# An attention bias moved from the matrix engine to VectorE

## The chip, the cores and the metric

The kernel runs on one core of one Trainium2 chip. The metric is the device time of one execution in microseconds (us). Three runs of the kernel before gave a median of 3687.57 us (3686.64 to 3689.46).

Engines are named as the profile names them: PE is the matrix engine TensorE (PEld its weight loads), DVE is VectorE, ACT is ScalarE, POOL is GpSimd, SP issues DMAs. SBUF is the working memory, PSUM the memory that PE writes its results to.

## The reference

The reference is one layer of an encoder on 16 meta tokens and 2048 tokens of width 1024: an input projection, a convolution branch, an attention branch, an output projection, and 32 experts of which each token takes four. The change is in the attention, whose core is, cut:

```python
dist = jnp.abs(qpos[:, :, None] - kpos[:, None, :])
valid = (kpos >= 0)[:, None, :] & (kpos < S)[:, None, :] & (dist <= WINDOW)
alibi = slopes[:, :, None, None, None] * dist.astype(jnp.float32)[None, None]
s_win = jnp.where(valid, s_win - alibi, NEG_INF)
sink_col = jnp.broadcast_to(sink_f[None, :, :, None, None, None], s_win.shape[:-1] + (1,))
p = jax.nn.softmax(jnp.concatenate([s_meta, s_win, sink_col], axis=-1), axis=-1)
```

Queries come in 16 blocks of 128. Each sees 16 meta keys and a band of three blocks (400 keys in all). A score gets a penalty that grows with the distance (a slope for each of 8 heads), and minus 1e30 beyond a distance of 128 or outside the sequence. A learned sink value of each head joins the softmax.

## The kernel before, in words

`build` runs the stages one after the other, with a barrier of all engines between them: `project`, `attend`, `conv_norm`, `route`, `plan`, `experts`. Each stage is written by hand, engine by engine: the order of an engine's instructions is the order of the code, and the engines wait for each other by counting semaphores.

In `attend` the work is cut into 64 units (16 blocks of queries, 4 units each). A unit is one pair of heads, i being the unit's number within its block (0 to 3); both heads together have 128 x 800 scores. The function `units` (line 678) lays out the tasks of an engine: in step s the engine does each task for unit s minus the task's lag. The first 8 and the last 8 steps are written out (static steps); the 48 steps between are a loop of 6 rounds of 8 steps, in which waits and addresses are worked out from the loop's register.

- PE, step s: `score(s)` (line 764) into one of two pairs of PSUM banks of `s_ps`, chosen by i; then `value(s-3)` (line 796), the product of probabilities and values; then `turn(s-2)` (line 784), the transposes of the probabilities. In `score`, line 771 multiplies queries by keys, and line 775 adds the bias by multiplying an identity matrix with a stored bias tile, into the same banks. In blocks 0 and 15 line 781 adds a second tile with minus 1e30 for the keys outside the sequence.
- DVE, step s: `soft(s)` (line 874): the maximum of the scores from PSUM (line 877, "the reduce") and its negative (line 883, `neg_top`); then `invert(s-2)` (line 891); then `convolve(s)` (line 901), two multiply-adds of the convolution branch (line 191), which run here to fill DVE; then `store(s-5)` in every second step (line 898).
- ACT, step s: `exps(s-1)` (line 825), two exponentials from PSUM; `spread_inverse(s-4)`; `copies(s-2)` (line 838), the transposed probabilities from PSUM to SBUF.
- POOL: small sums for the sink, and in `ahead` (line 745) the copies for the next block: queries and keys in units with i = 1 (lines 720 and 721), values in units with i = 3 (line 726).

Before the first unit DVE builds the distances and the bias tiles (lines 860 to 872), while POOL stages block 0 and fills three tiles for later stages (lines 732 to 735). PE waits for the bias (line 818).

## Time and profile before

| | |
|---|---|
| median of three runs | 3687.57 us |
| the profiled execution, its own time | 3688.14 us |
| its span, first to last instruction | 3685.6 us |
| attention, from PE's first product to DVE's last store | 519.5 to 772.9 us of the span |
| PE busy | 3495.2 us (95%) |
| DVE busy | 2333.9 us (63%) |
| ACT busy | 1543.0 us (42%) |
| POOL busy | 807.0 us (22%) |

The span leaves 2.5 us of the execution's own time outside it. A timeline row gives the start, the length, the engine, the line, the operation, what it writes and reads, and how many instructions were merged into the row; in brackets the idle time of the engine just before it and what ended it. The length recorded of a DVE instruction overlaps the next one's by a little. Matmul ends are modelled, so PE's slots are read from start to start.

### The profile page before, as it was taken

The numbers are of one execution on the slowest core, as the hardware profiler recorded it, in microseconds if no ns is written. First come the engines' busy times: TensorE is split into PE (matmuls) and PEld (weight loads), VectorE is DVE, ScalarE is ACT, GpSimd is POOL, SyncE is SP. The second block draws the span as 40 slices with busy tenths as digits, with TensorE's granted clock in tenths as the row PEclk, the third lists the DMA queues.
The fourth block names the chain that finished last, engine by engine and source line by source line (L and its number), as shares of the span: only waits on it lengthen the run. The fifth ranks groups of instructions, "written<-read, shape, count | busy, mean of one in ns | idle before, by whom it ended". The sixth has DMA issues, their size and how long they took to land.

```text
span 3685.6 us, 62478 instructions
## 1 busy us (share of the span) xinstructions
PE 3495.2 (95%) x22114; PEld 3055.6 (83%) x22114; DVE 2333.9 (63%) x3458; ACT 1543.0 (42%) x2160; POOL 807.0 (22%) x772
## 2 busy tenths in 40 slices
PE   7989979977993999999999999999999999999998
PEld 5766756645772999999999999999999999999997
DVE  2799986654554555555555565566567666676675
ACT  2222226663442333334444444444444445445454
POOL 0000012222221222222222222222222222222222
PEclk7999989988995999999999999999999999999999
DMA  3000000012223455555566666566766767777666
GB/s 111 23 19 17 6 24 0 0 49 72 92 100 117 143 150 158 163 162 173 172 184 185 183 190 188 175 208 203 227 202 209 227 217 221 212 228 224 204 216 200
DMA packets 385138, 539.45 MB, mean 146 GB/s; under 512 B 22210, under 2 KB 288451, under 8 KB 384996
## 3 DMA queue, kind: packets, MB, share of 16 engines
q1 hardware_dynamic: 356372, 454.56, 37.4%
q0 software_dynamic: 25712, 82.50, 9.8%
q8 instruction: 75, 1.23, 0.1%
q10 hardware_dynamic: 2944, 0.88, 0.1%
q14 instruction: 35, 0.29, 0.0%
HBM read 478.48 MB, written 59.38 MB: 146 GB/s over the span
## 4 chain that ended last, share of the span: by engine, by line
PE 67%; DMA 0%; DVE 0%; issue 0%; ACT 0%; SPq 0%; ACTq 0%
PE experts_gu_ps L1862 14%; PE experts_gu_ps L1861 14%; PE experts_gu_ps L1863 14%; PE experts_dn_ps L1877 8%; PE experts_dn_ps L1875 8%; PE experts_dn_ps L1876 8%; PE experts_xt_ps L1840 2%; DMA experts_raw<-in_w_gate_up 0%; DVE experts_wl L1909 0%; ACT experts_wh L1777 0%; DVE experts_xl L1917 0%; ACT experts_xh L1783 0%; SPq L1678 0%; SPq L1570 0%; SPq L1574 0%
## 5 line engine op out<-in xcount | busy, mean ns | idle before, releaser
L1861 PE MATMUL experts_gu_ps<-experts_xh,experts_wh 128*128 128x256 f32 (+12 forms) x4096 | 1185.9, 290 | 8.1 <-issue 6.5
L1862 PE MATMUL experts_gu_ps<-experts_xl,experts_wh 128*128 128x256 f32 (+12 forms) x4096 | 1186.4, 290 | 0.2 <-issue 0.2
L1863 PE MATMUL experts_gu_ps<-experts_xh,experts_wl 128*128 128x256 f32 (+12 forms) x4096 | 1185.5, 289 | 0.0
L1909 DVE TENSOR_TENSOR experts_wl<-experts_raw,experts_wh 128x2048 fp32r<-128x2048 f32 x388 | 1011.7, 2614 | 201.3 <-ACT experts_wh L1777 201.3
L1861 PEld LDWEIGHTS experts_gu_ps<-experts_xh,experts_wh 128*128 128x128 f32 x4096 | 779.5, 190 | 10.9 <-issue 9.9
L1862 PEld LDWEIGHTS experts_gu_ps<-experts_xl,experts_wh 128*128 128x128 f32 x4096 | 779.9, 190 | 1.4 <-issue 0.3
L1863 PEld LDWEIGHTS experts_gu_ps<-experts_xh,experts_wl 128*128 128x128 f32 x4096 | 779.6, 190 | 0.3 <-issue 0.3
L1777 ACT ACTIVATE experts_wh<-experts_raw 128x2048 fp32r<-128x2048 f32 x388 | 740.4, 1908 | 18.5 <-DMA experts_raw<-in_w_gate_up 18.0
L1942 DVE TENSOR_SCALAR experts_g_act<-experts_gu_ps,bias_gu 128x256 f32<-128x256 f32 (+1 forms) x256 | 137.9, 539 | 642.4 <-PE experts_gu_ps L1863 642.4
L1875 PE MATMUL experts_dn_ps<-experts_wh,experts_ah 128*128 128x512 f32 x1232 | 491.4, 399 | 0.0
L1877 PE MATMUL experts_dn_ps<-experts_wh,experts_al 128*128 128x512 f32 x1232 | 481.8, 391 | 0.0
L1805 ACT ACTIVATE experts_sg<-experts_g_act 128x256 f32<-128x256 f32 (+1 forms) x256 | 118.2, 462 | 867.4 <-DVE experts_g_act L1942 867.4
L1876 PE MATMUL experts_dn_ps<-experts_wl,experts_ah 128*128 128x512 f32 x1232 | 480.1, 390 | 0.0
L1727 POOL TENSOR_TENSOR experts_sg<-experts_g_act,experts_sg 128x256 f32<-128x256 f32 (+1 forms) x256 | 245.8, 960 | 927.8 <-ACT experts_sg L1805 803.7
L191 DVE SCALAR_TENSOR_TENSOR conv<-hc,taps,conv (+2 forms) x960 | 400.9, 491 | 5.5 <-issue 1.2
L1752 POOL DMA_INDIRECT out<-experts_y_rows,experts_kept x77 | 122.2, 1587 | 818.3 <-ACT experts_y_rows L1822 799.4
L1877 PEld LDWEIGHTS experts_dn_ps<-experts_wh,experts_al 128*128 128x128 f32 x1232 | 231.1, 188 | 50.1
L1876 PEld LDWEIGHTS experts_dn_ps<-experts_wl,experts_ah 128*128 128x128 f32 x1232 | 231.8, 188 | 45.5
L1875 PEld LDWEIGHTS experts_dn_ps<-experts_wh,experts_ah 128*128 128x128 f32 x1232 | 231.5, 188 | 44.4
L1822 ACT ACTIVATE experts_y_rows<-experts_dn_ps,experts_kept 128x512 f32<-128x512 f32 x154 | 106.1, 689 | 384.7 <-PE experts_dn_ps L1877 384.7
L459 PE MATMUL project_u_ps<-project_xT,project_w_in 128*128 128x256 f32 (+1 forms) x1152 | 249.3, 374 | 0.0
L459 PEld LDWEIGHTS project_u_ps<-project_xT,project_w_in 128*128 128x128 f32 x1152 | 215.3, 200 | 25.0
(230 smaller groups left out, 3688.3 us busy)
## 6 DMA issues: line engine op xcount, KB each, us to landing
experts_raw<-in_w_gate_up SPq DMA_DIRECT2D x520, 512.0 KB, 4.4
experts_raw<-in_w_down SPq DMA_DIRECT2D x256, 512.0 KB, 4.7
project_x_rows<-in_x SPq DMA_DIRECT2D x16, 512.0 KB, 3.5
route_x_t<-in_x SPq DMA_DIRECT2D x16, 512.0 KB, 3.9
hn_rows<-route_hn SPq DMA_DIRECT2D x16, 512.0 KB, 2.8
out<-route_h2b SPq DMA_DIRECT2D x16, 512.0 KB, 2.9
project_w_in<-in_w_in SPq DMA_DIRECT2D x8, 896.0 KB, 12.2
conv_norm_w_raw<-in_w_out SPq DMA_DIRECT2D x2, 1024.0 KB, 11.1
```

The costliest lines, as they stand in the source:

```text
L191: return k.nc.vector.scalar_tensor_tensor(out=k.conv[:, c, ds(first, width)], in0=k.hc[:, c, ds(first + (1 + t), width)], scalar=k.taps[:, ...
L459: mm = nc.tensor.matmul(u_ps[:, c, half, 0:cols], w_in[:, kk, first:first + P], xT[par][:, kk, 0:cols], start=kk == 0, stop=kk == KD - 1)
L1727: pool.tensor_tensor(sg[f % 2][:, 0:width], g_act[f % 2][:, 0:width], sg[f % 2][:, 0:width], ALU.mult).then_inc(gs_ready, 1)
L1777: nc.scalar.activation(wh[c % 3][:, part * 4:part * 4 + 4, :], raw[of][:, :, :], ACT.Copy) \
L1861: nc.tensor.matmul(o, h[:, kk, at], xh[:, kk, 0:width], start=kk == 0, stop=False)
L1862: nc.tensor.matmul(o, h[:, kk, at], xl[:, kk, 0:width], start=False, stop=False)
L1863: mm = nc.tensor.matmul(o, lo[:, kk, at], xh[:, kk, 0:width], start=False, stop=kk == KD - 1)
L1875: nc.tensor.matmul(o, ah[:, f, at], h[:, f, :], start=f == 0, stop=False)
L1876: nc.tensor.matmul(o, ah[:, f, at], lo[:, f, :], start=False, stop=False)
L1877: mm = nc.tensor.matmul(o, al[:, f, at], h[:, f, :], start=False, stop=f == F - 1)
L1909: nc.vector.tensor_tensor(wl[c % 3][:, ks, :], raw[(2 * c + part) % 3][:, :, :], wh[c % 3][:, ks, :].bitcast(F32), ALU.subtract) \
L1942: nc.vector.tensor_scalar(g_act[f % 2][:, 0:width], gu_ps[:, f % 2, 0, 0:width], bias_gu[:, f, ds(e, 1)], LIMIT, ALU.add, ALU.min) \
```

## The change

The bias tiles are now ordinary float tiles, the identity and edge tiles go, and PE's `score` is the product of queries and keys alone. In `soft` DVE first adds the bias tile to the scores from PSUM, into one of two SBUF tiles `scores`, in one operation per unit (both heads); in blocks 0 and 15 it then writes minus 1e30 over the 128 keys outside the sequence; the reduce and ACT's exponentials read the SBUF tile. PE's `score` waits for the add of two units earlier (`scores_taken`), where it waited for the exponentials (`exp_done`); the add waits for the exponentials of two units earlier, and the reduce for the add.

```diff
-        bias = sb("bias", [P, N_Q, KEYS], F32R)
-        edge = sb("edge", [P, P], F32R)
-        ident = sb("ident_r", [P, P], F32R)
+        bias = sb("bias", [P, N_Q, KEYS])
+        scores = two("scores", [P, N_KV, KEYS])
...
-                    wait(pe, exp_done, u - 1)
-                    at = [s_ps[:, i % 2 * N_KV + g, :] for g in range(N_KV)]
+                    wait(pe, scores_taken, u - 1)
                     for g in range(N_KV):
-                        nc.tensor.matmul(at[g][:, 0:KEYS], q_block[bp][half[g], i, :], k_band[bp][half[g], :],
-                                         start=True, stop=False)
-                    outer = isinstance(b, int) and b in (0, BLOCKS - 1)
-                    for g in range(N_KV):
-                        mm = nc.tensor.matmul(at[g][:, 0:KEYS], ident[:, :], bias[:, g * GROUP + i, :],
-                                              start=False, stop=not outer)
-                    if outer:
-
-                        cut = META if b == 0 else META + 2 * P
-                        for g in range(N_KV):
-                            mm = nc.tensor.matmul(at[g][:, cut:cut + P], ident[:, :], edge[:, :], start=False, stop=True)
+                        mm = nc.tensor.matmul(s_ps[:, i % 2 * N_KV + g, 0:KEYS], q_block[bp][half[g], i, :],
+                                              k_band[bp][half[g], :], start=True, stop=True)
                     mm.then_inc(scores_ready, 1)
...
-                pe.wait_ge(bias_made, 1)
...
-                        ins = nc.scalar.activation(probs[:, i, g, :], s_ps[:, i % 2 * N_KV + g, 0:KEYS], ACT.Exp,
+                        ins = nc.scalar.activation(probs[:, i, g, :], scores[i % 2][:, g, :], ACT.Exp,
...
-                nc.vector.tensor_scalar(edge[:, :], dist[:, 0:P], 0.0, NEG, ALU.mult, ALU.add)
-                nc.vector.tensor_copy(ident[:, :], k.ident[:, :])
...
-                ins.then_inc(bias_made, 1)
+                setup.after(ins)
...
-                    nc.vector.tensor_reduce(top[:, i, :], s_ps[:, i % 2 * N_KV:i % 2 * N_KV + N_KV, 0:KEYS], AX_X,
-                                            ALU.max).then_inc(top_ready, 1)
+                    wait(dve, exp_done, u - 1)
+                    nc.vector.tensor_tensor(scores[i % 2][:, :, :], s_ps[:, i % 2 * N_KV:i % 2 * N_KV + N_KV, 0:KEYS],
+                                            bias[:, :, :].rearrange("p (g i) n -> p i g n", g=N_KV)[:, i, :, :],
+                                            ALU.add).then_inc(scores_taken, 1)
+                    dve.wait_ge(scores_taken, u + 1)
+                    if isinstance(b, int) and b in (0, BLOCKS - 1):
+
+                        cut = META if b == 0 else META + 2 * P
+                        setup.after(nc.vector.memset(scores[i % 2][:, :, cut:cut + P], NEG))
+                    nc.vector.tensor_reduce(top[:, i, :], scores[i % 2][:, :, :], AX_X, ALU.max).then_inc(top_ready, 1)
```

How the instructions stand on DVE, for a unit with i = 3 in the loop, with the semaphores that each waits for. Before:

```order
L877 TENSOR_REDUCE attend_top<-attend_s_ps 128x2 [waits attend_scores_ready]
L883 SCALAR_TENSOR_TENSOR attend_neg_top<-attend_top,attend_neg_sink 128x2 [waits attend_top_ready,attend_exp_done,attend_gap_ready]
L891 RECIPROCAL attend_inverse<-attend_total 128x2 [waits attend_o_ready,attend_total_ready]
L910 REGISTER_ALU
L191 ISA [waits attend_conv_step]
L191 SCALAR_TENSOR_TENSOR conv<-hc,taps,conv 128x272
L910 REGISTER_ALU
L191 ISA [waits attend_conv_step]
L191 SCALAR_TENSOR_TENSOR conv<-hc,taps,conv 128x272
L876 REGISTER_ALU
```

The same unit on DVE now:

```order
L864 TENSOR_TENSOR attend_scores<-attend_s_ps,attend_bias 128x800 [waits attend_exp_done,attend_scores_ready]
L872 TENSOR_REDUCE attend_top<-attend_scores 128x2 [waits attend_scores_taken]
L877 SCALAR_TENSOR_TENSOR attend_neg_top<-attend_top,attend_neg_sink 128x2 [waits attend_top_ready,attend_exp_done,attend_gap_ready]
L885 RECIPROCAL attend_inverse<-attend_total 128x2 [waits attend_o_ready,attend_total_ready]
L904 REGISTER_ALU
L191 ISA [waits attend_conv_step]
L191 SCALAR_TENSOR_TENSOR conv<-hc,taps,conv 128x272
L904 REGISTER_ALU
L191 ISA [waits attend_conv_step]
L191 SCALAR_TENSOR_TENSOR conv<-hc,taps,conv 128x272
L862 REGISTER_ALU
```

One operation stands ahead of the reduce, and the reduce now waits for the result of the operation just in front of it; the rest keeps its order.

On PE, one step of the loop from `score` to the first transposes. Before:

```order
L771 MATMUL attend_s_ps<-attend_k_band,attend_q_block 128x400 [waits attend_exp_done]
L771 MATMUL attend_s_ps<-attend_k_band,attend_q_block 128x400
L775 MATMUL attend_s_ps<-attend_bias,attend_ident_r 128x400 x2
L802 REGISTER_ALU
L805 MATMUL attend_o_ps<-ident,attend_inverse 64x128 [waits attend_inverse_ready]
```

And now:

```order
L769 MATMUL attend_s_ps<-attend_k_band,attend_q_block 128x400 [waits attend_scores_taken]
L769 MATMUL attend_s_ps<-attend_k_band,attend_q_block 128x400
L791 REGISTER_ALU
L794 MATMUL attend_o_ps<-ident,attend_inverse 64x128 [waits attend_inverse_ready]
```

The bias products are gone, and the first product waits for a count that DVE raises instead of one that ACT raised.

## Rows read from the trace of the kernel before

**Rows 1.** Timeline, PE, one step of the loop (start us, length us, engine, line).
```profile
563.16 0.94 PE L771 MATMUL attend_s_ps<-attend_k_band,attend_q_block 64*128 64x400 f32 x4
564.03 0.63 PE L775 MATMUL attend_s_ps<-attend_bias,attend_ident_r 128*128 128x400 f32 x2
564.60 0.44 PE L805 MATMUL attend_o_ps<-ident,attend_inverse 128*64 128x128 f32 x4
...
567.01 0.94 PE L771 MATMUL attend_s_ps<-attend_k_band,attend_q_block 64*128 64x400 f32 x4
```

**Rows 2.** Groups by line, DVE, 550 to 740 us: count, busy, mean ns, idle.
```profile
L877 DVE TENSOR_REDUCE attend_top<-attend_s_ps 128x2 f32<-128x800 f32 x50 | 49.6, 992 | 54.4 <-PE attend_s_ps L775 54.4
```

**Rows 3.** Timeline, DVE and POOL, two units of the loop (i = 1, 2).
```profile
568.55 0.99 DVE L877 TENSOR_REDUCE attend_top<-attend_s_ps 128x2 f32<-128x800 f32 x1 [1.07 <-PE attend_s_ps L775]
569.68 0.16 DVE L883 SCALAR_TENSOR_TENSOR attend_neg_top<-attend_top,attend_neg_sink 128x2 f32<-128x2 f32 x1
569.79 0.17 DVE L891 RECIPROCAL attend_inverse<-attend_total 128x2 f32<-128x2 f32 x1
...
570.03 1.27 DVE L191 SCALAR_TENSOR_TENSOR conv<-hc,taps,conv 128x272 f32<-128x272 f32 x2
570.11 0.90 POOL L720 COPY attend_q_block<-qT 128x512 f32 x1
...
573.87 0.93 DVE L191 SCALAR_TENSOR_TENSOR conv<-hc,taps,conv 128x272 f32<-128x272 f32 x2
...
574.73 0.41 DVE L898 TENSOR_TENSOR qT<-attend_o_ps,attend_wide 128x256 f32 x1
```

**Rows 4.** Timeline, DVE, a static step (unit 4), and the start of the convolution.
```profile
523.70 1.41 DVE L185 TENSOR_SCALAR conv<-hc,taps,tap_bias 128x272 f32<-128x272 f32 x4
...
535.07 0.16 DVE L883 SCALAR_TENSOR_TENSOR attend_neg_top<-attend_top,attend_neg_sink 128x2 f32<-128x2 f32 x1
535.15 0.16 DVE L891 RECIPROCAL attend_inverse<-attend_total 128x2 f32<-128x2 f32 x1
...
535.23 0.90 DVE L191 SCALAR_TENSOR_TENSOR conv<-hc,taps,conv 128x272 f32<-128x272 f32 x2
```

**Rows 5.** By line, DVE: lengths in ns, least/median/most.
```profile
L534 DVE TENSOR_TENSOR project_qk_rows<-project_q_ps,project_small x16: 691/691/692, 81.0 to 488.2; 128x512 f32<-128x512 f32 x16
...
L1069 DVE TENSOR_TENSOR conv<-conv,conv_norm_mean_ps x4: 2275/2284/2289, 779.0 to 810.9; 128x2048 f32<-128x2048 f32 x4
```

**Rows 6.** By line, DVE: lengths while POOL is at work too.
```profile
L1917 DVE TENSOR_TENSOR experts_xl<-experts_xt_ps,experts_xh x160: 679/692/696, 1186.7 to 3663.8; 128x512 fp32r<-128x512 f32 x160
...
L1909 DVE TENSOR_TENSOR experts_wl<-experts_raw,experts_wh x388: 2279/2294/3672, 1171.6 to 3676.4; 128x2048 fp32r<-128x2048 f32 x194
```

**Rows 7.** Groups by line and form, DVE: a memset.
```profile
L1928 DVE MEMSET experts_dn_ps<- 128x1024 f32 x1 | 0.9, 912 | 0.2 <-issue 0.2
```

**Rows 8.** Timeline, POOL, DVE and PE, from the set-up to the first product.
```profile
512.37 0.41 DVE L863 TENSOR_SCALAR attend_edge<-attend_dist 128x128 fp32r<-128x128 f32 x1
512.70 2.47 DVE L864 CAST attend_ident_r<-ident 128x128 fp32r<-128x128 f32 x1
...
514.14 0.95 POOL L735 MEMSET attend_zeros<- 128x1024 f32 x1
...
515.42 3.97 DVE L868 SCALAR_TENSOR_TENSOR attend_bias<-attend_dist,attend_far 128x400 fp32r<-128x400 f32 x8
...
519.49 1.71 PE L771 MATMUL attend_s_ps<-attend_k_band,attend_q_block 64*128 64x400 f32 x4 [15.41 <-DVE attend_bias L868]
```

**Rows 9.** Timeline, DVE, the last reduce and the last store.
```profile
761.48 0.99 DVE L877 TENSOR_REDUCE attend_top<-attend_s_ps 128x2 f32<-128x800 f32 x1 [2.30 <-PE attend_s_ps L781]
...
772.48 0.42 DVE L898 TENSOR_TENSOR qT<-attend_o_ps,attend_wide 128x256 f32<-128x256 f32 x1 [4.08 <-ACT attend_wide L851]
```

**Rows 10.** Busy time by stretch: PE, PEld, DVE, ACT, POOL, clock, DMA.
```profile
763.00:773.00 10.00, 7.73 (x84) 5.41 (x82) 1.50 (x5) 5.16 (x13) 0.39 (x3) 1.00 0.01 2
800.00:830.00 30.00, 11.82 (x32) 5.18 (x32) 20.61 (x8) 22.77 (x25) 18.39 (x16) 0.69 0.00 0
```

More of the change, by code:

```diff
@@ L646, in attend @@
         dist_made = sem("dist_made")
-        bias_made = sem("bias_made")
         sink_loaded = sem("sink_loaded")
@@ L652, in attend @@
         scores_ready = sem("scores_ready")
+        scores_taken = sem("scores_taken")
         top_ready = sem("top_ready")
```

## The prediction, made before the changed kernel ran

> **What bounds the kernel now.** The page's slices show PE busy nearly throughout; the change touches only the attention, 519.5 to 772.9 us, so I read that stretch. First the timeline of PE in the loop [rows 1]: a step lasts from one first product to the next, 567.01 - 563.16 = 3.85 us. Its slots, start to start, are 0.87 us for queries by keys, 0.57 us for the bias products (564.60 - 564.03), and 2.41 us for the values and transposes (567.01 - 564.60). They fill the step: PE sets the pace. Next, the wait that answers to it: DVE's reduce waits for PE's bias products 54.4 us in 50 units, 1.09 us each [rows 2]. The reader is to see in this that DVE has about 1.1 us to spare in a unit, no more. Then DVE's own timeline [rows 3], for the work of a unit without that wait.
>
> From start to start, DVE takes 1.13 us from the reduce to neg_top (0.99 us of work and 0.14 us until its own result is there), 0.11 us to the reciprocal, 0.24 us to the convolution. In the unit with i = 1 the two multiply-adds take 1.27 us, as POOL's copy of the queries runs beside them; with i = 2 they take 0.86 us (574.73 - 573.87) and the store 0.41 us more [rows 3]. So both kinds of unit occupy DVE for the same 2.75 us, of 3.85 us. The stretched pair comes in every odd unit: with i = 3 it is the copy of the values.
>
> **What goes from PE.** In 64 units the bias products, 0.57 us each [rows 1], and in blocks 0 and 15 the edge products. PE's step becomes 3.85 - 0.57 = 3.28 us. If PE stayed the bound that would be worth 36 us.
>
> **What comes to DVE.** One add of 800 elements a unit, one operand in PSUM, one in SBUF. The trace has that kind at 512 elements, 691 ns, and at 2048 elements, 2284 ns [rows 5]; on the line between them 800 elements take 691 + 288 x 1.037 = 990 ns. The reduce must then wait for the add as neg_top does for the reduce: 0.14 us. Together 1.13 us, against 1.09 us of idle time. The reduce now reads SBUF; I take its length as unchanged (0.99 us, [rows 2]), between nothing and 0.1 us either way.
>
> A DVE instruction that waits for nothing starts 0.08 us before the recorded end of the one in front (535.15 against 535.07 + 0.16 [rows 4]). So a unit in the loop takes 1.13 (add) + 1.13 + 0.11 + 0.24 + 1.27 - 0.08 = 3.80 us, odd or even. DVE becomes the bound, with PE at 3.28 us behind it: 0.05 us less per unit than now, 2 us in the 48 units of the loop. The gain of PE is thus nearly all covered by the cost on DVE.
>
> Queued behind the add's new wait (for the exponentials of two units earlier) is all of DVE, but that wait should be met early: ACT starts them from neg_top, and the add stands more than a whole unit behind that neg_top. The reduce's wait for the add is the 0.14 us above. PE's wait for the add of two units earlier is met one unit ahead. The ACT edit (SBUF as source) lies on an engine that the page has busy 42% of the span, beside PE and DVE; I cost it at nothing. Without that cover, up to 0.1 us on each of two exponentials would fall on the last unit alone.
>
> **The port that DVE and POOL share.** An operation of two SBUF operands is stretched at times: 2279 to 3672 ns for the same 2048 columns. One with a PSUM operand is not: 160 of them lie within 679 and 696 ns [rows 6]. The add is of the second kind, so POOL's copies should not hold it; bounds: nothing, or at the most the rest of a copy that runs into the next unit, some 0.4 us in every fourth unit (5 us in all).
>
> **Start.** The two removed operations (0.41 and 2.47 us [rows 8]) stood beside the last far tile, while POOL filled three tiles until 514.14 + 0.95 = 515.09 us; the bias tiles began at 515.42 and took 3.97 us. PE's first scores no longer wait for them. If the far tile gets its turn where the edge tile did (by 512.9 us), the first add starts at 513.0 + 3.97 + 0.4 for the sink and two waits = 517.4 us; if DVE is held until POOL has done, at 519.6 us. I take the middle, 518.5 us. The trace shows a copy held through all three of POOL's operations [rows 8]. The Trainium skill (SBUF — State Buffer, section "SBUF: two separate sides") says that a DVE operation with two SBUF inputs competes for the shared ports only with a GpSimd operation that reads SBUF; the three fills read none, so by that rule the bias tiles run beside them and the early end, 517.4 us, holds: 1.1 us less than the sum below.
>
> **The sum, along DVE.** The fill of minus 1e30 (256 elements) in blocks 0 and 15 has no row; between 0.16 us, the shortest operation [rows 4], and 0.91 us for 1024 elements [rows 7], I take 0.3 us, and 0.14 us until it is seen.
>
> - Unit 0: 1.13 + 0.44 + 1.13 + 0.08 + 1.33 (four starts of the convolution, 1.41 - 0.08) + 0.82 (the pair in a static step, 0.90 - 0.08 [rows 4]) = 4.93 us. Units 1 to 3, the last two with a reciprocal (0.08): 3.60 + 3.68 + 3.68 us. Together 15.9 us.
> - Units 4 to 7 and 56 to 59, static: 1.13 + 1.13 + 0.08 + 0.08 + 0.82 = 3.24 us, plus 0.33 us where a store stands: 13.3 and 13.6 us.
> - Units 8 to 55: 48 x 3.80 = 182.4 us.
> - Units 60 to 62, without convolution, need under 3.28 us of DVE; there PE bounds: 9.8 us.
>
> The last add starts at 518.5 + 15.9 + 13.3 + 182.4 + 13.6 + 9.8 = 753.5 us. Before, 11.42 us passed from the last reduce's start to the end at 772.48 + 0.42 = 772.90 us [rows 9]; now the add and the fill stand ahead (1.57 us), and PE has done the values and transposes of that step (2.41 us) beside them: 10.6 us. The end of the stage is 764.1 us, 8.8 us earlier. All later stages stay as they are. The profiled execution took 3688.1 us, 0.6 us above the median of three; 3688.1 - 8.8 = 3679.3, and less that 0.6 gives about 3679 us. What this measurement can tell from no change is about 0.2%, 7.4 us: faster means under 3680.2 us, slower over 3695.0 us.
>
> **Rivals.**
> - *PE stays the bound.* The add would have to vanish in idle time: 0.57 x 64 = 36 us less, 3651 us. Rows 1 speak for it, the 1.09 us of rows 2 against it: the add and its wait are larger. 3%.
> - *The stretched pairs come loose.* With DVE and POOL shifted against each other, POOL's copy may fall beside the add, and the odd units take 0.4 us less: 24 x 0.4 = 10 us more gained, 3669 us. Against it: POOL's copies are released by neg_top, as now, so they meet the same pair. 11%.
> - *Each instruction costs its dispatch when DVE never rests.* In the loop 0.24 us pass from the reciprocal to the convolution where the static step has 0.08 us [rows 3, 4]; if the add and the reduce each pay that 0.16 us, a unit takes 4.12 us: 48 x 0.32 = 15 us more than forecast, 3694 us. Against: the instruction in front of each is long enough to hide it. 11%.
> - *PE's clock falls: slower.* PE now rests 0.5 us in every step. Beside long pauses the granted clock was 0.69 (800 to 830 us, PE busy 11.8 us of 30); in the tail of the attention, with PE busy 7.7 us of 10, it stayed at 1.00 [rows 10]. At the low level, 1.2 GHz, the four score products took 1.71 us where at 2.4 GHz they take 0.94 us [rows 8, 1], 1.82 times. PE's step would be 3.28 x 1.82 = 6.0 us, and 60 units at 2.15 us more than now give 3816 us. It decides as soon as PE's step passes DVE's 3.80 us, that is, when the low level holds in over a fifth of the steps. The Trainium skill (TensorE: Matmul & The Clock Gate, section "A second HAM failure mode") tells of a kernel whose short pauses between groups of matmuls made the clock swing; that would be this case. The tail in rows 10 speaks against it. 5%.
>
> **How the numbers follow.** The forecast, DVE as the bound at about 3.80 us, has 70%; its own range is 3673 to 3686 us (0.1 us a unit in 48 units is 5 us, the start 1.1 us, the fills and the tail 2 us). Some 40 of the 70 lie under 3680.2 us. With the two faster rivals, 54% for faster; 30 of the forecast and 7 of the dispatch rival, 37% for within 0.2%; 9% for slower. The range from 3668 to 3692 us takes in the loose pairs and most of the dispatch rival and leaves out PE as the bound and the clock.
>
> **What would show it.** Right: a PE row of the score product idle for DVE's add in nearly every unit; no idle time before the add; an add of 0.99 us; 3.8 us from add to add in the loop; the store's end near 764 us. Wrong: idle time of DVE before the add (PE or ACT is the bound), a pair of multiply-adds under 1.0 us in odd units, gaps of over 0.2 us ahead of the add or the reduce, or a granted clock under 0.9 in the stretch.

## The result

| | before | changed kernel |
|---|---|---|
| time, median (runs) | 3687.36 us (4: 3686.64 to 3689.46) | 3666.55 us (4: 3662.52 to 3669.15) |
| profiled execution, its span | 3688.1, 3685.6 us | 3664.2, 3662.4 us |
| first DVE operation of the attention | 510.4 us | 506.5 us |
| end of the attention's last store | 772.9 us | 755.8 us |
| attention, from the one to the other | 262.6 us | 249.2 us |
| from there to the first operation of the experts | 389.9 us | 391.4 us |
| experts, to the end of the span | 2522.8 us | 2515.3 us |

The ratio is 0.9942, 95% interval 0.9926 to 0.9957: 20.8 us faster, where 8.4 us were forecast. The time lies below the stated range.

The table already says that the prediction's sum covers only a part. Of the 23.2 us between the two spans, 13.3 are gained in the attention, 7.5 in the experts, 3.8 before the attention begins, and 1.5 are lost in the middle. The last two rows and the 3.8 us lie in stages that the change does not touch. (The profiled execution of the changed kernel took 3664.2 us, 2.4 us below the median of its runs; so the spans lie further apart than the medians.)

The page of the changed kernel, its first part (engine, busy us and share of the span, instructions; PEld is the weight load):

```profile
PE 3459.8 (94%) x21970; PEld 3033.3 (83%) x21970; DVE 2390.6 (65%) x3528; ACT 1547.3 (42%) x2160; POOL 807.5 (22%) x772
```

PE has lost 35 us of busy time and DVE has gained 57, as the edit says. The timeline of DVE and POOL in the changed kernel, two units of the loop (i = 1, 2), answers to [rows 3]:

```profile
569.58 0.98 DVE L864 TENSOR_TENSOR attend_scores<-attend_s_ps,attend_bias 128x800 f32<-128x800 f32 x1
570.59 0.99 DVE L872 TENSOR_REDUCE attend_top<-attend_scores 128x2 f32<-128x800 f32 x1
571.72 0.16 DVE L877 SCALAR_TENSOR_TENSOR attend_neg_top<-attend_top,attend_neg_sink 128x2 f32<-128x2 f32 x1
571.83 0.17 DVE L885 RECIPROCAL attend_inverse<-attend_total 128x2 f32<-128x2 f32 x1
572.07 1.22 DVE L191 SCALAR_TENSOR_TENSOR conv<-hc,taps,conv 128x272 f32<-128x272 f32 x2
572.09 0.50 POOL L725 COPY attend_v_band<-v 128x384 f32 x1
...
573.22 0.98 DVE L864 TENSOR_TENSOR attend_scores<-attend_s_ps,attend_bias 128x800 f32<-128x800 f32 x1
...
575.77 0.91 DVE L191 SCALAR_TENSOR_TENSOR conv<-hc,taps,conv 128x272 f32<-128x272 f32 x2
576.60 0.41 DVE L892 TENSOR_TENSOR qT<-attend_o_ps,attend_wide 128x256 f32 x1
576.93 0.98 DVE L864 TENSOR_TENSOR attend_scores<-attend_s_ps,attend_bias 128x800 f32<-128x800 f32 x1
```

From add to add 3.64 and 3.71 us, and no gap on DVE that another engine ends. Over the 48 loop units the mean is 3.683 us (before, from reduce to reduce, 3.845). The groups by line for DVE, 550 to 730 us (count | busy us, mean ns | idle us before them), answer to [rows 2]:

```profile
L872 DVE TENSOR_REDUCE attend_top<-attend_scores 128x2 f32<-128x800 f32 x49 | 48.3, 986 | 1.7
L864 DVE TENSOR_TENSOR attend_scores<-attend_s_ps,attend_bias 128x800 f32<-128x800 f32 x49 | 47.9, 978 | 0.3 <-PE attend_s_ps L769 0.3
...
L877 DVE SCALAR_TENSOR_TENSOR attend_neg_top<-attend_top,attend_neg_sink 128x2 f32<-128x2 f32 x49 | 7.9, 161 | 6.9
```

The 54.4 us for which DVE waited for PE have become 0.3 us: DVE is now the bound; the experiments below test that. The idle time left before the reduce is 1.7 us in 49 units, 0.03 us each; before neg_top it is 6.9 us, 0.14 us each. The waits of the changed kernel from 510 to 765 us (engine, line, what it waited for: us in total, times, longest) show the other side:

```profile
PEld attend_o_ps L794 <- DVE qT L892: 34.6, 26, 1.5
...
DVE attend_scores L864 <- PE attend_s_ps L769: 2.8, 7, 0.9
```

PE's value products now wait for DVE's store, once in two units (26 times). And the busy time by stretch, 614 to 645 us (PE, PEld, DVE, ACT, POOL, then PE's clock), in the changed kernel:

```profile
614.00:645.00 31.00, 28.13 (x279) 18.86 (x278) 28.82 (x54) 20.77 (x64) 7.60 (x22) 1.00 0.00 0
```

PE rests 2.9 us of 31 (none in this stretch before), and its granted clock stays at 1.00 (of 2.4 GHz).

### The profile page after: what moved, and what is told of

The parts are those of the page before. It is cut to its first block, busy times and chain, and to the rows that moved or that the text cites. A ratio compares the mean times of both kernels' runs of the same rounds, so it can differ in the third digit from the quotient of the medians.

```text
span 3662.4 us, 62317 instructions
## 1 busy us (share of the span) xinstructions
PE 3459.8 (94%) x21970; PEld 3033.3 (83%) x21970; DVE 2390.6 (65%) x3528; ACT 1547.3 (42%) x2160; POOL 807.5 (22%) x772
## 3 DMA queue, kind: packets, MB, share of 16 engines
q8 instruction: 74, 1.21, 0.1%
## 4 chain that ended last, share of the span: by engine, by line
PE 68%; DMA 0%; DVE 0%; ACT 0%; issue 0%; SPq 0%; ACTq 0%
PE experts_gu_ps L1856 14%; PE experts_gu_ps L1855 14%; PE experts_gu_ps L1857 14%; PE experts_dn_ps L1871 8%; PE experts_dn_ps L1869 8%; PE experts_dn_ps L1870 8%; PE experts_xt_ps L1834 2%; DMA experts_raw<-in_w_gate_up 0%; DVE experts_wl L1903 0%; ACT experts_wh L1771 0%; DVE experts_xl L1911 0%; ACT experts_xh L1777 0%; SPq L1672 0%; SPq L1564 0%; SPq L1568 0%
```

## Experiments

All stage times below are read as in the table, each from one profiled execution.

**The two kernels once more.**

> The kernel before once more. Theory A: 3686 to 3690 us, projection end at 509.4 us, and the same stalls of TensorE at the entries of the experts' loops (6.5 us in 5). Theory B: projection end or stalls differ by some us from the first profile, and the times spread as those of the changed kernel do (7 us).

> The changed kernel once more, nothing edited. Of the 20.8 us between the medians the attention shows 13.3 us in the profiles (first VectorE instruction to last store: 262.6 us before, 249.2 us after); 3.8 us stand in the projection, whose code is the same, and about 8 us in the experts. Theory A (these 8 to 12 us belong to the program, by where its code lies): the ratio stays at 0.994, and a new profile shows again an experts stage some 8 us shorter than that of the kernel before. Theory B (they differ from one execution to the next): the new profile shows a projection end near 509 us again in some executions, and times between 3662 and 3674 us, with the attention unchanged at 249 us. In both the attention takes 249 us.

Measured: before again 3687.63 us, ratio 1.0004 [0.9995, 1.0013]; changed again 3666.42 us (5 runs), ratio 0.9948 [0.9934, 0.9961]. The second profiles read, for before and changed, 508.4 and 503.1 us to the attention, 262.5 and 250.7 us in it, 390.7 and 390.6 us in the middle, 2524.6 and 2514.0 us in the experts. So two gains are there in both pairs: in the mean of the two, 12.6 us in the attention and 9.0 us in the experts; less 0.7 us in the middle they make 20.9 us, about the 20.8 of the medians. So theory A holds for the experts and theory B for what lies before the attention. The time to the attention differs by 3.4 us between two executions of the changed kernel, nearly as much as between the first profiles of the two kernels (3.8 us). The busy time by stretch shows what goes with it. Before, and then the changed kernel again (the seventh figure of each row is PE's granted clock):

```profile
20.00:50.00 30.00, 21.03 (x100) 13.45 (x101) 8.64 (x18) 8.42 (x21) 0.00 (x0) 0.61 0.24 93
50.00:80.00 30.00, 30.00 (x116) 23.74 (x115) 1.97 (x6) 5.92 (x14) 0.00 (x0) 0.65 0.05 18
```

```profile
20.00:50.00 30.00, 20.91 (x129) 15.54 (x130) 8.67 (x18) 9.50 (x23) 0.00 (x0) 0.94 0.29 111
50.00:80.00 30.00, 30.00 (x116) 23.07 (x117) 4.10 (x10) 6.96 (x16) 0.00 (x0) 0.78 0.05 18
```

At 0.61 and 0.65 the attention begins at 510.4 us, at 0.94 and 0.78 at 503.1. In between lie before again (0.62, 0.70; 508.4) and the changed kernel's first profile (0.67, 0.72; 506.5). What sets the clock there was not tried; that it is scatter and not the change is read from the medians, which leave no room for a third gain.

**Only PE's half.**

```diff
-    nc.tensor.matmul(at[g][:, 0:KEYS], q_block[...], k_band[...], start=True, stop=False)
-    ... (the bias and edge products)
+    mm = nc.tensor.matmul(at[g][:, 0:KEYS], q_block[...], k_band[...], start=True, stop=True)
```

> Leaves out the bias and the edge values altogether: the kernel before without TensorE's bias and edge products, all else as before. It prices the removal alone. Theory (TensorE paces the attention before): steps of 3.28 us in place of 3.845 us, the attention 262.6 - 64 x 0.56 = about 227 us, and VectorE (2.75 us a unit) still waits before its reduce. Its code on TensorE is as long as the changed kernel's: theory A (code position) expects the experts stage of the changed kernel, some 8 us shorter than before; so 3687 - 36 - 8 = 3643 us, theory B 3651 us, give or take 4 us. Rival: another engine (ScalarE) bounds the step above 3.4 us, which would show as waits of TensorE.

Measured: attention 226.9 us, 35.6 us less, as the products at 0.57 us a unit say. The loop takes 3.28 us a unit. The kernel leaves the bias out, so its scores are others and lead to other experts, and the run as a whole (3725.01 us, ratio 1.0107) cannot be compared: its experts stage takes 2601.7 us. What is read from it is that without DVE's part PE's part is worth the full 36 us.

**Only DVE's half.** The add stands ahead of the reduce, the products stay on PE and the reduce still reads PSUM.

```diff
+    nc.vector.tensor_tensor(scores[i % 2][:, :, :], s_ps[...], bias[...].bitcast(F32)..., ALU.add).then_inc(scores_taken, 1)
+    dve.wait_ge(scores_taken, u + 1)
     nc.vector.tensor_reduce(top[:, i, :], s_ps[...], AX_X, ALU.max).then_inc(top_ready, 1)
```

> Adds the bias twice: the kernel before with VectorE's add of the bias put in front of the reduce, into two SBUF tiles that nothing reads; TensorE's products stay, and the reduce still reads PSUM but waits for the add. It prices the addition alone. Theory (VectorE's unit is 3.68 us, with 1.01 us from add to reduce): VectorE fits under TensorE's 3.845 us, so the step in the loop stays 3.845 us and the time is that of before within 4 us, the first unit 1 us later. Rival (the prediction's 1.13 us from add to reduce, a unit of 3.80 us): the same step, but VectorE's idle time before the add falls to 0.05 us or less; under the theory it is 0.16 us.

Measured: 3695.59 us (6 runs), ratio 1.0029 [1.0017, 1.0041]; the loop takes 3.91 us a unit, the first four units 5.2 us more than before. That it would all fit beside PE was wrong. The group of the add in this kernel, 550 to 730 us, and the wait of PE's value products in the same stretch (us in total, times, longest):

```profile
L879 DVE TENSOR_TENSOR attend_scores<-attend_s_ps,attend_bias 128x800 f32<-128x800 f32 x46 | 45.6, 992 | 6.6 <-PE attend_s_ps L777 5.4
```

```profile
PEld attend_o_ps L807 <- DVE qT L904: 9.0, 23, 0.5
```

DVE waits for PE in half of the units, and for nobody in the others: neither engine sets the pace alone. The 0.06 us a unit can be placed. From PE's bias products to its value products the loop takes 0.56 us in even units, as before, and 0.68 us in odd ones; every other slot of PE is as long as before. The value products wait there for DVE's store, in 23 of the 46 units, and with the add in front the store comes later. The experts stage takes 2528.2 us (3.1 us of it in one wait of PE for DVE, which the other kernels do not have): DVE's half alone brings nothing there.

**PE's code made longer again.** In the 16 units of the attention that are written out, eight semaphore instructions each are put on PE's queue, which nobody waits for. The trace has 124 more on it, 4 short of what the change took out of PE's program (64 products, each with its weight load).

```diff
+        pad = sem("pad")
...
+                    if isinstance(b, int):
+                        for n in range(8):
+                            pe.sem_inc(pad, 1)
```

> The changed kernel with 128 semaphore instructions added to TensorE's static units (8 in each of 16), as many instructions as the bias and edge products and their weight loads were in TensorE's code; nothing waits for them. So far the experts stage took 2514 to 2515 us in two profiles of the changed kernel and 2523 to 2525 us in two of the kernel before, with the same passes. Theory A (position of TensorE's code: its loops over the experts are fetched with fewer stalls where the code ahead is shorter): the experts stage goes back toward 2523 us and the stalls of TensorE there from about 1 to about 6 us; the attention grows by under 2 us; the time is about 3675 us. Rival (something that the attention leaves behind, or the shorter code on other engines): the experts stage stays at 2514 to 2515 us and the time at 3667 us.

Measured: 3674.35 us (5 runs), ratio 0.9961 [0.9947, 0.9975]. The attention takes 250.5 us, as in the changed kernel; the experts are back at 2524.3 us. The waits of PE in the experts stage that are put down to "issue" (idle time in which the engine waited for nothing that the profile shows), of before, the changed kernel and this one in this order:

```profile
PE experts_gu_ps L1861 <- issue: 6.5, 5, 2.2
```

```profile
PE experts_gu_ps L1855 <- issue: 1.5, 1, 1.5
```

```profile
PE experts_gu_ps L1859 <- issue: 6.0, 4, 1.8
```

In before PE stands still five times for up to 2.2 us with nothing that it waits for; in the changed kernel once. The code of the experts is the same in both; on PE it is a row of loops, one for each width of a pass. 124 instructions that do nothing, in a stage that ends 390 us ahead, bring back four of the pauses and the stage's time. So the gain in the experts hangs on PE's program ahead of these loops. This leaves two theories: its length, or the place at which it puts the loops. The page has a queue that moves instructions (transfers, MB, share), here of the changed kernel, 1.21 MB / 74 = 16.4 kB a transfer:

```profile
q8 instruction: 74, 1.21, 0.1%
```

The trace has the time of each transfer, and the pauses follow them. In before, transfers start at 2042.3, 2999.7, 3200.7 and 3468.6 us, and PE's four long pauses end at 2045.1, 3002.7, 3203.9 and 3472.4 us; in the changed kernel the one pause ends at 2116.3 us, behind a transfer at 2113.4 us. In the traces of all runs here but pe_only and no_conv, whose experts get other tokens, there are 27 pauses, with those at other lines than in the rows above: each begins 0.5 to 2.4 us behind the start of a transfer and ends 2.4 to 3.7 us behind it, though most of the 55 or 56 transfers of the stage bring no pause. All 22 pauses of over 1 us stand between the last product of one loop and the first of the next. What PE waits for there is thus, as far as times can show it, its code.

**Length or place.** The same padding at three more lengths: 128 instructions in the kernel before, 256 and 64 in the changed one. In PE's program before has 128 instructions more than the changed kernel, so the first two both put the experts' loops 256 behind their place there. The edit for 256, against the padding above:

```diff
                     if isinstance(b, int):
-                        for n in range(8):
+                        for n in range(16 + 4 * (b == 0 and i == 0)):
                             pe.sem_inc(pad, 1)
```

> The kernel before, unchanged in what it computes, with 128 semaphore instructions more on PE's queue in the written-out units of the attention, for which nobody waits. PE's program ahead of the experts was 128 instructions shorter in the changed kernel than before, and its experts took 2514.0 to 2515.3 us against 2522.8 to 2524.6. The trace has a queue of instruction transfers of 1.23 MB / 75 = 16.4 kB each. Theory 'place': what counts is where the experts' loop lies against the borders of these transfers, and it comes round again after one of them; taken as 256 instructions (an estimate, from 64 bytes each), before with 128 more lies as the changed kernel does: experts at 2515 us, one pause of PE put down to issue in place of four or five, the attention 1 to 2 us longer for the padding, 3680 us in all. Theory 'length': the more instructions ahead, the worse: experts at 2523 us or more, 3688 to 3697 us. The Trainium skill (Runtime: NRT & Kernel Launch, section 'Instruction fetch mechanics') states blocks of 16 KiB, 256 instructions, and that a taken branch whose target is not in the window of two such blocks waits for a fetch; that is the theory of the place.

Measured: the experts take 2516.3 us, with one pause, in place of 2522.8 to 2524.6; the attention 264.0 us. In all 3682.40 us (10 runs), ratio 0.9989 [0.9979, 0.9998]: a longer program, and no slower (0.1% faster, with an interval that just leaves out 1).

> The changed kernel with 256 semaphore instructions more on PE's queue in the written-out units of the attention. With 124 more the experts took 2524.3 us. Theory 'place' (borders of the instruction transfers of 16.4 kB, estimate 256 instructions): it lies as without padding again, experts at 2515 us with one pause or two; the attention 2 to 3 us longer, 3669 us in all. Theory 'length': experts at 2524 us or more, 3677 us or more.

Measured: experts 2516.9 us with one pause; 3671.66 us (5 runs), ratio 0.9962 [0.9948, 0.9976]. The padding cost more in the attention than expected (254.5 us, 4 to 5 more), the experts came out as the place says.

> The changed kernel with 64 semaphore instructions more on PE's queue in the written-out units. Theory 'place': it does not say on which side this place falls; experts either near 2515 or near 2524 us, or between, if each of the pauses has its own border. Theory 'length': about half way, 2519 to 2520 us with two or three pauses. The attention within 1 us of the changed kernel's.

Measured: experts 2512.3 us and no such pause of PE; 3664.01 us (4 runs), ratio 0.9943 [0.9927, 0.9960], not to be told from the changed kernel. The waits of PE in the experts stage, of the padded kernel before and of the changed one with 256:

```profile
PE experts_gu_ps L1865 <- issue: 2.2, 1, 2.2
```

```profile
PE experts_gu_ps L1859 <- issue: 2.2, 1, 2.2
```

| instructions more than the changed kernel | kernel | pauses of PE | experts |
|---|---|---|---|
| 0 | changed, twice | 1 and 1 | 2515.3, 2514.0 us |
| 64 | changed, padded | 0 | 2512.3 us |
| 124 | changed, padded | 4 | 2524.3 us |
| 128 | before, twice | 5 and 4 | 2522.8, 2524.6 us |
| 256 | before, padded | 1 | 2516.3 us |
| 256 | changed, padded | 1 | 2516.9 us |

The other traces fit in: copies_first and copies_timed below, with the PE program of the changed kernel, have one pause and 2515.0 us each, and before with DVE's half alone (128) has five.

So length falls: 64 is no worse than nothing and 256 nearly as good. Two different kernels with the same place have the same stage. That the place comes round after 256 instructions was an estimate ahead of the runs, and it held; a slow place around 124 to 128 alone would look the same, as nothing over 256 was run. The Trainium skill (Runtime: NRT & Kernel Launch, section "Instruction fetch mechanics") says that instructions come in blocks of 256 and that a taken branch to a target outside the two blocks at hand waits for a fetch. The stage times in the table and the pauses behind transfers agree with it, but which instruction waits at the entry of a loop no row shows.

The pauses are 5 us of the 7.5 us between the first profiles of the two kernels. Most of the rest stands right behind one of them. The busy time by stretch of before, around its longest pause (2.15 us, to 3472.4 us):

```profile
3470.00:3475.00 5.00, 2.85 (x20) 2.64 (x20) 2.16 (x1) 2.49 (x2) 1.57 (x1) 0.90 1.05 278
3475.00:3480.00 5.00, 5.00 (x37) 5.00 (x36) 0.40 (x2) 0.00 (x0) 0.00 (x0) 0.76 1.06 280
```

The granted clock fell to its low level (1.2 GHz) at 3474.0 us, for 3.4 us, and PE's products took 0.41 us in place of 0.28. That costs 1.7 us more. Behind the other pauses of before and behind the one of the changed kernel (1.5 us) it did not fall.

**POOL's copies at another place.** First `ahead`, which makes the copies, one step earlier in POOL's order (copies_first); then also a wait for the convolution in the odd units, so that the copies start behind DVE's pair (copies_timed).

```diff
-                units(pool, [(0, gap), (0, ahead), (1, add_sink)])
+                units(pool, [(0, ahead), (0, gap), (1, add_sink)])
```

```diff
+                    if i % 2 == 1:
+                        pool.wait_ge(conv_step, u * 2 + CC)
```

> The changed kernel with POOL's copies for the next block put in front of the small sum that waits for neg_top, so that they run beside VectorE's add and reduce and not beside its two multiply-adds. Theory (the 1.25 us pairs in odd units are VectorE held by these copies on a port that both use, and an add with one operand in PSUM isn't held): the pairs take 0.9 us in all units, 24 odd units of the loop are 0.35 us shorter, the loop goes from 176.8 to about 168.5 us, and the time is about 3658 us. Rival (add and reduce are held by the copies as well, or the copies delay POOL's sums so that ScalarE or VectorE waits): loop within 2 us of 176.8 us or longer.

Measured: 3667.40 us, ratio 0.9943 [0.9926, 0.9959], the loop 177.8 us in place of 176.8: nothing gained. The timeline of this kernel, DVE and POOL in an even unit, shows why:

```profile
590.49 1.26 DVE L191 SCALAR_TENSOR_TENSOR conv<-hc,taps,conv 128x272 f32<-128x272 f32 x2
...
590.62 0.84 POOL L719 COPY attend_q_block<-qT 128x512 f32 x1
```

The copies only met another pair, that of the even unit in front.

> The changed kernel with POOL's copies for the next block put in front of POOL's small sum, and held until VectorE has done the multiply-adds of the unit before, so that they start beside VectorE's store and add. In the run that only put them first, they met the multiply-adds of the even unit before instead, and the loop took 177.8 us. Theory (only the two-operand multiply-adds are held by the copies; add, reduce and store, with an operand in PSUM or one operand, aren't): every pair takes 0.9 us, copies run unstretched (0.6, 0.5 and 0.5 us), odd units take about 3.35 us and even ones 3.68 us, the loop 176.8 - 24 x 0.35 = 168.5 us, and the time is 0.9942 x before less 8 us, a ratio of about 0.992. Rival (the add or the reduce, which read SBUF too, are held as the pairs were): add or reduce in odd units over 1.2 us, loop near 177 us.

Measured: 3665.06 us (5 runs), ratio 0.9942 [0.9928, 0.9955]; the loop takes 174.4 us, 2.4 less. Timeline of this kernel, DVE and POOL, and then two rows of its groups, DVE, 550 to 730 us:

```profile
592.94 0.92 DVE L191 SCALAR_TENSOR_TENSOR conv<-hc,taps,conv 128x272 f32<-128x272 f32 x2
...
594.13 0.61 POOL L719 COPY attend_q_block<-qT 128x512 f32 x1 [0.99 <-DVE conv L191]
594.68 0.51 POOL L720 COPY attend_k_band<-kT 128x384 f32 x1
```

```profile
L866 DVE TENSOR_TENSOR attend_scores<-attend_s_ps,attend_bias 128x800 f32<-128x800 f32 x50 | 49.2, 985 | 3.4 <-PE attend_s_ps L771 1.3
L191 DVE SCALAR_TENSOR_TENSOR conv<-hc,taps,conv 128x272 f32<-128x272 f32 x99 | 45.8, 501 | 4.5
```

The pairs are loose (0.92 us; a mean of 501 ns an operation in place of 578) and the copies run beside the add at 0.61 us, without holding it (985 ns). But odd units take 3.54 us and not 3.35: PE's value products wait for DVE's store, so its scores come later and DVE's add begins to wait for them (3.4 us of idle time before it, where the changed kernel has 0.3). The rest of the gain is behind the next bound. In the whole time 2.4 us are below what the runs can tell.

**The convolution left out of DVE's loop.**

```diff
-                    for c in range(i % 2 * 2, i % 2 * 2 + 2):
-                        dve.wait_ge(conv_step, (b * 2 + i // 2) * CC + (c + 1))
-                        conv_add(k, c, t, first, width).then_inc(conv_step, 1)
```

> Leaves out the 120 multiply-adds of the convolution in the attention (the last 272 columns are unfinished); otherwise the changed kernel. Theory (VectorE is the bound of the changed attention at 3.68 us a unit, TensorE next at 3.28 us): without them VectorE needs under 2.8 us, TensorE becomes the bound, a step of the loop is 3.28 to 3.30 us, the loop about 158 us and the attention about 230 us. Rival (a chain of waits through ScalarE bounds at 3.68 us): the step stays above 3.5 us. The total time isn't compared, as other values choose other experts.

Measured: a step of 3.28 us and an attention of 226.6 us. The kernel leaves work out, so other values choose other experts and its time (3648.16 us, one run) is not compared. The add's group in this kernel, 550 to 730 us:

```profile
L864 DVE TENSOR_TENSOR attend_scores<-attend_s_ps,attend_bias 128x800 f32<-128x800 f32 x53 | 52.5, 991 | 32.0 <-PE attend_s_ps L769 32.0
```

With less work on DVE the add waits for PE again, 0.6 us a unit, and the step is the prediction's 3.28 us of PE. So DVE was the bound in the changed kernel, and PE is the next one, 0.4 us a unit behind.

**The reduce without its wait.** It takes the maximum of the scores in PSUM, without the bias, and so needs no result of the add. PE's scores now wait for the reduce as well, and ACT's exponentials for the add; in blocks 0 and 15 the wait for the add stays.

```diff
+    wait(pe, top_ready, u - 1)
...
+    act.wait_ge(scores_taken, u + 1)
...
-    dve.wait_ge(scores_taken, u + 1)
...
-    nc.vector.tensor_reduce(top[:, i, :], scores[i % 2][:, :, :], AX_X, ALU.max).then_inc(top_ready, 1)
+    nc.vector.tensor_reduce(top[:, i, :], s_ps[...], AX_X, ALU.max).then_inc(top_ready, 1)
```

> The changed kernel with the reduce reading the scores from PSUM, so without the bias, and not waiting for the add; TensorE waits for the reduce as well before it writes the banks again, and ScalarE for the add. The maximum is that of the scores without bias. It prices the wait between add and reduce. Theory (the wait costs 0.11 us over the next start without one: 1.01 us from add to reduce against 0.90): units 0.11 us shorter, the loop 176.8 - 5 = 171.5 us, if TensorE's longer wait stays hidden. The prediction had 0.22 us for it (0.14 us after the end, 0.08 us of lost overlap): the loop would be 10.5 us shorter, 166 us.

Measured: 3657.67 us in one run, the loop 171.6 us. The timeline of this kernel, DVE:

```profile
591.11 0.98 DVE L866 TENSOR_TENSOR attend_scores<-attend_s_ps,attend_bias 128x800 f32<-128x800 f32 x1
592.01 0.98 DVE L874 TENSOR_REDUCE attend_top<-attend_s_ps 128x2 f32<-128x800 f32 x1
593.13 0.16 DVE L879 SCALAR_TENSOR_TENSOR attend_neg_top<-attend_top,attend_neg_sink 128x2 f32<-128x2 f32 x1
```

Without the wait the reduce starts 0.90 us behind the add, 0.08 us before the add's recorded end; with it 1.01 us. The wait costs 0.11 us a unit: 48 x 0.11 = 5.3 us, and the loop lost 5.1 to 5.2 us against the two profiles of the changed kernel. From the reduce to neg_top, whose wait stayed, it is 1.12 us as before.

## Why the prediction missed

In the attention the mechanism was right: DVE becomes the bound, and most of PE's gain is covered by its cost. One term of its sum was too large, the wait of the reduce for the add. Outside the attention a step was wrong: that all later stages stay as they are. The attention alone gained 4.5 us more than forecast, which would have left the time near 3674.5 us, inside the range; some 9 us from the experts took it below 3668 us.

- **PE's step, 3.28 us, and its worth alone, 36 us: held** (3.28 without the convolution, 35.6 us without the bias).
- **DVE becomes the bound: held**, and so the rivals fall. PE is not the bound (0.3 us of waiting in 49 units). One of the signs named for it did not come: PE's score products waited for DVE's add once (3.1 us), not in nearly every unit. PE waits a slot later, before the value products, for DVE's store. The pairs of the odd units are still stretched (1.22 us), so that the time came out near the loose-pairs rival (3669 us) is chance; it comes from elsewhere. No dispatch is added between the add and the reduce. The clock stays at 1.00 with PE pausing 2.9 us in 31: the second failure mode that the Trainium skill tells of (TensorE: Matmul & The Clock Gate, section "A second HAM failure mode") does not come in this loop.
- **The step "3.80 us a unit" failed by 0.12 us.** The add takes 0.978 us (forecast 0.99), but what was wrong is "0.14 us": the wait of the reduce for the add was taken from neg_top's wait for the reduce, and it leaves only 0.03 us. From add to reduce it is 1.01 us, not 1.13. The rest of the unit was as read from [rows 3] (1.13, 0.11, 0.24 to 0.29, the pair, the store). 182.4 - 176.8 = 5.6 us more gained: the greatest term of the miss in the attention. The run without the wait shows it too: against no wait it costs 0.11 us, where the sum had 0.22 (0.14, and 0.08 of overlap lost). The prediction's range did allow 0.1 us a unit.
- **The start was mis-chosen between its bounds.** The first add came at 513.36 us, 6.8 us behind the first DVE operation; 8.1 us were taken, 7.0 us was the early end. The timeline of POOL and DVE in the changed kernel:

```profile
508.85 1.00 POOL L731 IOTA attend_empty<- 97x768 int32 x1
509.15 3.97 DVE L854 SCALAR_TENSOR_TENSOR attend_bias<-attend_dist,attend_far 128x400 f32<-128x400 f32 x8
509.78 0.80 POOL L733 MEMSET attend_empty<- 97x768 int32 x1
510.50 0.95 POOL L734 MEMSET attend_zeros<- 128x1024 f32 x1
...
513.36 0.99 DVE L864 TENSOR_TENSOR attend_scores<-attend_s_ps,attend_bias 128x800 f32<-128x800 f32 x1
```

  Eight operations with two SBUF operands run at their 3.97 us beside three fills of POOL. By the rule of the Trainium skill that the prediction weighed (SBUF — State Buffer, section "SBUF: two separate sides") they should, since the fills read no SBUF; the trace agrees, and the middle was the wrong choice: 1.3 us more gained.
- **The static blocks and the fill: near, in part by luck.** Block 0 took 15.8 us (15.9 forecast), units 4 to 7 14.4 (13.3), 56 to 59 14.1 (13.6), 60 to 62 9.9 (9.8); the fill took 0.27 us (0.3). Block 0 came out only because two errors cancel: its units were 1.0 us shorter than summed, and the add of unit 4 then waited 0.91 us for PE, which was costed at nothing. Behind it one pair met a copy (1.50 us), and the add of unit 8 waited 0.45 us for PE. Together 1.6 us less gained.
- **The tail: 11.5 us, forecast 10.6: 0.9 us less gained.** It took for granted that PE would have got its 2.41 us out of the way beside the add. The timeline of the changed kernel, DVE and PE:

```profile
744.30 0.99 DVE L864 TENSOR_TENSOR attend_scores<-attend_s_ps,attend_bias 128x800 f32<-128x800 f32 x1 [0.15 <-PE attend_s_ps L769]
745.41 0.27 DVE L871 MEMSET attend_scores<- 128x256 f32 x1
745.72 0.99 DVE L872 TENSOR_REDUCE attend_top<-attend_scores 128x2 f32<-128x800 f32 x1
...
746.94 0.17 DVE L885 RECIPROCAL attend_inverse<-attend_total 128x2 f32<-128x2 f32 x1
747.16 0.44 PE L794 MATMUL attend_o_ps<-ident,attend_inverse 128*64 128x128 f32 x4 [0.44 <-DVE attend_inverse L885]
...
755.35 0.42 DVE L892 TENSOR_TENSOR qT<-attend_o_ps,attend_wide 128x256 f32<-128x256 f32 x1 [4.08 <-ACT attend_wide L839]
```

  PE was ready, but its next products need a reciprocal that stands behind the reduce and neg_top on DVE. From the last reduce to the end it is 10.06 us where it was 11.42 [rows 9]: 1.4 us less, not 2.4.
- **"All later stages stay as they are" failed.** With the above (5.6 + 1.3 - 1.6 - 0.9), 13.3 us are gained in the attention for the 8.8 forecast; the experts gave some 9 us more, and the padded kernels show that they hang on where PE's code lies. To cost removed instructions by their run time alone missed this; neither a bound nor a rival stood for it. The profile of before held a sign: idle time of PE in the experts put down to "issue". The range reached to 3668 us only by the loose pairs, and missed.
- **The ACT edit at nothing: held.** In the loop nothing waits for the exponentials, but for 0.2 us once.

## What to carry to other kernels

To move work from the bounding engine to another is worth the slack that is left there, and here that was a tenth of a microsecond in each unit. So the price of a wait between two operations must come from a pair of the same kinds; where there is none, it needs bounds of its own, since 0.1 us a unit is 5 us in the loop. When a change takes instructions out of a written-out part, look in the loops behind it for idle time put down to "issue", and for transfers of instructions just ahead of it, and compare stage by stage before the whole difference is put down to the stage that was edited. Test what lies in the others by padding with instructions that do nothing, in several lengths, in the kernel before too.

## What the runs showed of the hardware beyond that

- A wait for the result of the operation just in front is no fixed price on DVE: 0.03 us of idle time behind an add of 800 elements a row, 0.14 us behind a reduce to two. Against no wait at all (0.08 us of overlap) the former costs 0.11 us. Which property of the two operations makes the difference was not tried.
- Semaphore instructions on PE that take part in nothing moved a stage that begins some 390 us later by up to 12 us: it took 2512.3 us with 64 of them, 2524.3 with 124, 2516.9 with 256.
- A single pause of 2.15 us on PE, in a stage where it is otherwise busy, was followed by 3.4 us at the low clock (1.2 GHz). The length alone does not decide it: a pause of 1.64 us in pe_pad was followed by 3.4 us of low clock too, one of 2.47 us in the second profile of before was not.
- POOL's copy beside an add with one operand in PSUM ran at 0.61 us (0.84 to 0.90 beside a pair with two SBUF operands), and the add stayed at 0.98 us.
- The same program reached its attention at times 3.4 us apart from one execution to the next, with PE's granted clock between 0.67 and 0.94 from 20 to 50 us.
